# Weights stored block by block, tokens loaded first, and the third output weight piece placed and multiplied otherwise

**Profile.** One profiled execution on the slowest core, in us unless ns is written; L12 is line 12 of the kernel. 1 busy time (PEld: TensorE's weight loads), 2 busy tenths in 40 slices (PEclk: granted clock), 3 DMA queues, 4 the chain that ended last, 5 costly groups with the idle time before them and its releaser, 6 DMA issues.

```text
span 806.3 us, 14618 instructions; the slowest of 8 cores (745.3 to 806.3 us)
## 1 busy us (share of the span) xinstructions
PE 689.6 (86%) x4852; PEld 399.4 (50%) x4852; DVE 482.6 (60%) x926; ACT 440.6 (55%) x932; POOL 138.4 (17%) x108
## 2 busy tenths in 40 slices
PE   2379998998859898999997879889897999898993
PEld 0244444566636654444575656535644554463551
DVE  4845767764358857749842378744543673561584
ACT  2625586522267664554532568469545548854552
POOL 3000101211044410101110234202005511010000
PEclk9999999999988999999998979999999999999998
DMA  8997974799581008926977450049644006485022
GB/s 190 237 148 141 195 97 54 90 130 149 125 117 22 2 6 100 125 32 80 121 122 137 112 85 2 1 56 168 146 80 53 1 2 82 78 188 179 1 106 107
DMA packets 102363, 77.98 MB, mean 97 GB/s; under 512 B 3753, under 2 KB 97611, under 8 KB 102284
## 3 DMA queue, kind: packets, MB, share of 16 engines
q0 software_dynamic: 82240, 45.88, 45.2%
q1 hardware_dynamic: 20044, 31.10, 11.4%
HBM read 101.87 MB, written 20.97 MB: 152 GB/s over the span
## 4 chain that ended last, share of the span: by engine, by line
PE 55%; DVE 16%; ACT 12%; DMA 8%; issue 7%; DVEq 0%; SPq 0%; ACTq 0%; POOLq 0%
PE pball L1234 12%; PE pball L877 11%; PE pball L1009 10%; PE pball L1100 7%; DVE sb_region L2274 4%; PE pball L1190 3%; ACT sb_region L1831 3%; DMA ndk<-sb_ring 2%; PE pball L709 2%; ACT sb_region L1834 2%; DVE sb_region L2277 2%; PE pball L1132 2%; DMA sb_wbuf<-ev_w_in 2%; DMA sb_wbuf<-od_w_in 2%; ACT sb_region L1868 2%
## 5 line engine op out<-in xcount | busy, mean ns | idle before, releaser
L1912 ACT ACTIVATE sb_region<-pball 128x1024 bf16<-128x1024 f32 x64 | 63.3, 1016 | 35.4 <-PE pball L1132 35.4
L1009 PE MATMUL pball<-sb_region,sb_wbuf 128*128 128x512 bf16 x320 | 75.3, 385 | 5.3 <-DMA sb_wbuf<-ev_w_in 4.9
L1009 PE MATMUL pball<-sb_hT,sb_wbuf 128*128 128x512 bf16 x320 | 74.5, 382 | 4.4 <-DMA sb_wbuf<-ev_w_in 2.9
L1902 ACT COPY sb_ring<-pball 128x256 f32<-128x256 f32 x80 | 29.7, 373 | 56.0 <-PE pball L1100 20.1
L2187 DVE SCALAR_TENSOR_TENSOR sb_region<-sb_region,sb_vA 128x1024 f32<-128x1024 f32 x24 | 30.8, 1284 | 36.5 <-ACT sb_region L1762 36.5
L1009 PEld LDWEIGHTS pball<-sb_region,sb_wbuf 128*128 128x128 bf16 x320 | 30.7, 99 | 40.5 <-issue 7.6
L1234 PE MATMUL pball<-sb_wide,sb_ybuf 128*128 128x256 bf16 (+1 forms) x256 | 49.4, 340 | 1.2 <-DVE sb_ybuf L2595 0.9
L1009 PEld LDWEIGHTS pball<-sb_hT,sb_wbuf 128*128 128x128 bf16 x320 | 30.5, 98 | 39.2 <-issue 5.9
L1190 PE MATMUL pball<-sb_region 128*128 128x130 bf16 x512 | 38.6, 233 | 11.1 <-DVE sb_ring L2564 10.6
L2274 DVE TENSOR_TENSOR sb_region<-sb_region,sb_spec 128x1024 bf16<-128x1024 bf16 x64 | 40.0, 686 | 12.3 <-ACT sb_region L1811 10.2
L1706 ACT ACTIVATE sb_ring<-sb_x 128x1024 bf16<-128x1024 f32 (+1 forms) x32 | 33.2, 1036 | 23.8 <-DVE sb_x L2634 18.7
(11 more groups left out here) (214 smaller groups left out, 1512.7 us busy)
## 6 DMA issues: line engine op xcount, KB each, us to landing
sb_wbuf<-ev_w_in POOLq DMA_DIRECT2D x20, 512.0 KB, 9.6
sb_x<-xp SPq DMA_DIRECT2D x16, 512.0 KB, 8.8
y_p<-sb_x SPq DMA_DIRECT2D x16, 512.0 KB, 3.8
sb_wbuf<-od_w_in POOLq DMA_DIRECT2D x14, 512.0 KB, 7.0
sb_ring<-ev_w_in POOLq DMA_DIRECT2D x12, 512.0 KB, 8.5
sb_x<-w_mod POOLq DMA_DIRECT2D x4, 1024.0 KB, 33.7
sb_modw<-w_mod POOLq DMA_DIRECT2D x8, 512.0 KB, 6.9
sb_ring<-w_mod POOLq DMA_DIRECT2D x8, 512.0 KB, 6.6
```

Of the source, the lines that this page charges most:

```text
L1009: mm = te.matmul(pb[b], wb[:, kc, c2 * 128:(c2 + 1) * 128], HT(*a.tag)[:, kc, tb * 512:(tb + 1) * 512], start=(kc == 0), stop=(kc == 7))
L1912: ac.activation(E[i % 8], pball[:, b * 512:(b + 2) * 512], AF.Exp, scale=a.scale).then_inc(*done("att_act", (a.tag, "E", i)))
```

**Old kernel.**

- time, median of 3 runs: 813.67 us (812.76 to 816.83)
- profiled execution, its own time: 807.66 us
- its span on the slowest core, core 7: 806.3 us
- spans of the odd cores (prompts): 805.8 to 806.3 us
- spans of the even cores (latents): 745.3 to 752.3 us
- granted TensorE clock, mean of core 7: 0.964
- busy: TensorE, VectorE, ScalarE, GpSimd: 86%, 60%, 55%, 17%
- DMA software queue, share of the 16 engines: 45.88 MB, 45.2%
- DMA hardware queue, share of the 16 engines: 31.10 MB, 11.4%
- DMA packets under 2 KB: 97611 of 102363

**Reference program.**

```python
def adaln_in(x, g, mod):
    shift, scale, gate = jnp.split(mod[:, None, :], 3, axis=-1)
    return rms_norm(x, g) * (1 + scale) + shift, gate

def reference(...):
    ...
    for layer in range(DEPTH):
        j = layer // 2
        hp, gate_p = adaln_in(xp, norm_g[layer], cond_ctx @ w_mod[layer] + b_mod[layer])
        hs, gate_s = adaln_in(xs, norm_g[layer], cond_lat @ w_mod[layer] + b_mod[layer])
        if layer % 2 == 0:
            ...
            # even_mixer: h @ w_in (1024 x 4096); Hyena long convolution on 512 channels and
            # differential attention on 512; concatenate(y_a, y_b) @ w_out (1024 x 1024)
            out_p, (kp, vp) = even_mixer(hp, None, None, None, filt_p, lam, lam_init, ...)
            out_s, _ = even_mixer(hs, cache_diff_k[:, j], cache_diff_v[:, j], rope_df, filt_s, ...)
        else:
            # odd_mixer: h @ w_in (1024 x 2560); grouped-query attention; (o * silu(g)) @ w_out
            out_p, (kp, vp) = odd_mixer(hp, None, None, None, ...)
            out_s, _ = odd_mixer(hs, cache_gqa_k[:, j], cache_gqa_v[:, j], rope_gq, ...)
        xp = xp + gate_p * out_p
        xs = xs + gate_s * out_s
    y_prompt = rms_norm(xp, final_g)
    y_sample = rms_norm(xs, final_g)
```

**Patch.** The host now hands the five large weight matrices over block by block: each block of 256 (or 512) columns is one array in which a partition's eight rows lie one behind the other, so that a load reads 8 KB (or 16 KB) per partition in one run where it read eight runs of 1 KB (or 2 KB). On the prompts cores the first load of modulation weights waits until token tile 4 has landed, and the front's list is reordered. The third output weight piece of layer 0 stays where it was for group P, and its multiply is done in four quarters at later places; for group Q it goes to another buffer (`spec`), is loaded at block 5 of the projection, and is multiplied there in two parts. In layer 1 the gate row is copied at step 24 of group P's projection and not at step 6.

```diff
-    d_wmod = din("w_mod", [2, D, 3 * D])
-    d_evin = din("ev_w_in", [D, 4096])
-    d_evout = din("ev_w_out", [D, D])
-    d_odin = din("od_w_in", [D, 2560])
-    d_odout = din("od_w_out", [D, D])
+    d_wmod = din("w_mod_first", [4, 128, 8, 512])
+    d_wlate = din("w_mod_late", [16, 128, 8, 256])
+    d_evin = din("ev_w_in", [16, 128, 8, 256])
+    d_evout = din("ev_w_out", [2, 128, 8, 512])
+    d_odin = din("od_w_in", [10, 128, 8, 256])
+    d_odout = din("od_w_out", [2, 128, 8, 512])
...
                     return [(0, 256, wide[:, 0:2048].rearrange("p (a b) -> p a b", a=8)),
-                            (256, 256, RV(36992, [8, 256], BF16)), (512, 512, HT(g, l)[:, :, 512:1024])]
+                            (256, 256, RV(36992, [8, 256], BF16)),
+                            (512, 512, HT(g, l)[:, :, 512:1024] if g == "P" else
+                             spec.rearrange("p (a two) b -> p a (two b)", two=2))]
...
-                FRONT = [("S", 0), ("S", 1), ("S", 2), ("X", 0), ("M", 0), ("S", 4), ("X", 2), ("X", 4), ("M", 1), ("X", 6),
-                         ("S", 3), ("M", 2), ("M", 3), ("H", 0)]
+                FRONT = [("S", 0), ("S", 1), ("S", 2), ("X", 0), ("X", 2), ("S", 4), ("X", 4), ("X", 6), ("S", 3), ("M", 0),
+                         ("M", 1), ("M", 2), ("M", 3), ("H", 0)]
...
                         yield "V", at_unit[u], 0
+                        if back and self.g == "P" and u == 2:
+                            yield "D", 3, 0
...
                         yield "F", u, 0
+                        if back and self.g == "P" and u == 1:
+                            yield "D", 0, 0
...
-                        if back and u < 2:
-                            yield "D", u, 0
+                        if back and self.g == "P" and u == 1:
+                            yield "D", 1, 0
+                            yield "D", 2, 0
...
-                        if g == "P" and at == (18 if l == 0 else 6):
+                        if g == "P" and at == (18 if l == 0 else 24):
                             gate(g, l)
...
-                    gp.dma_start(out=w_of[W_BUFFER[n]][:], in_=w2d[:, c0:c0 + 256].rearrange("(kk p) c -> p kk c", p=128)
-                                 ).then_inc(*done(f"wb{W_BUFFER[n]}", n, 16))
+                    gp.dma_start(out=w_of[W_BUFFER[n]][:], in_=blocks[blk]).then_inc(*done(f"wb{W_BUFFER[n]}", n, 16))
...
                 def first_fill(f):
+                    if role == "prompts" and f == 0:
+                        pool.wait_ge("ld_x4", "P")
...
-                    gp.dma_start(out=first_w[f], in_=d_wmod[0][:, f * 512:f * 512 + 512].rearrange(
-                        "(kk p) c -> p kk c", p=128)).then_inc(*done(f"mb{f}", "all", 16))
+                    gp.dma_start(out=first_w[f], in_=d_wmod[f]).then_inc(*done(f"mb{f}", "all", 16))
...
+                                if (g, l) == ("Q", 0):
+                                    out_fill(g, l, 2)
...
-                        elif l == 0:
+                        elif (g, l) == ("P", 0):
                             out_fill(g, l, 2)
...
-                    pieces = [] if s else [0, 1] if g == "P" else [1] if l == 0 else []
+                    pieces = [] if s else [0, 1] if g == "P" else [1, 2] if l == 0 else []
...
                         elif what == "D":
-                            fold_gate(g, l, 2, i)
+                            fold_gate(g, l, 2, i, 4)
...
+    blocks = lambda w, n: np.ascontiguousarray(w.reshape(8, 128, -1, n).transpose(2, 1, 0, 3))
```

More of the change, by code:

```diff
@@ L1318, in gpsimd_program, with fill @@
                 fills = [0]
-                def fill(w2d, c0):
+                def fill(blocks, blk):
                     n = fills[0]
@@ L1334, in mod_fill @@
                         pool.wait_ge("filt_pe" if j == 0 else "filt_dve", ("tap", 1, 0 if j == 0 else 7))
-                    l, b = LATE_MOD[j]
-                    gp.dma_start(out=modw[j % nmw], in_=d_wmod[l][:, b * 256:b * 256 + 256].rearrange(
-                        "(kk p) c -> p kk c", p=128)).then_inc(*done(f"mw{j % nmw}", j, 16))
+                    gp.dma_start(out=modw[j % nmw], in_=d_wlate[j]).then_inc(*done(f"mw{j % nmw}", j, 16))
                 def first_fill(f):
+                    if role == "prompts" and f == 0:
+                        pool.wait_ge("ld_x4", "P")
                     if role == "latents" and f >= 2:
                         pool.wait_ge("mod_pe", (0, 2 * (f - 2)))
-                    gp.dma_start(out=first_w[f], in_=d_wmod[0][:, f * 512:f * 512 + 512].rearrange(
-                        "(kk p) c -> p kk c", p=128)).then_inc(*done(f"mb{f}", "all", 16))
+                    gp.dma_start(out=first_w[f], in_=d_wmod[f]).then_inc(*done(f"mb{f}", "all", 16))
                 def out_fill(g, l, j):
                     c0, n, w = out_w(g, l)[j]
-                    gp.dma_start(out=w, in_=(d_evout if l == 0 else d_odout)[:, c0:c0 + n].rearrange(
-                        "(kk p) c -> p kk c", p=128)).then_inc(*done(f"wo{j}", (g, l), 16))
+                    gp.dma_start(out=w, in_=(d_evout if l == 0 else d_odout)[
+                        c0 // 512][:, :, c0 % 512:c0 % 512 + n]).then_inc(*done(f"wo{j}", (g, l), 16))
                 def scaled_tiles(g, l):
@@ L1395, in gpsimd_program @@
                                     ends(pool, ("P", 0, "att"), ("P", 0, "wout"))
-                                fill(d_evin, blk * 256)
+                                fill(d_evin, blk)
                                 if g == "S" and blk % 2 == 1:
@@ L1408, in gpsimd_program @@
                                     mod_fill(j)
-                        base = 2048 if l == 0 else 0
+                        base = 8 if l == 0 else 0
                         for blk in range(8 if l == 0 else 10):
@@ L1436, in gpsimd_program @@
                                 col = (0, 1, 2, 6, 3, 4, 7, 5)[blk] if l == 0 else blk
-                            fill(d_evin if l == 0 else d_odin, base + col * 256)
+                            fill(d_evin if l == 0 else d_odin, base + col)
                         if g == "S" or l == 0:
@@ L2618, in gate, with fold_gate @@
                             *done("gate_dve", (l, "bc", half)))
-                def fold_gate(g, l, j, part):
+                def fold_gate(g, l, j, part, parts=2):
                     c0, n, w = out_w(g, l)[j]
@@ L2624, in fold_gate @@
                     dve.wait_ge("gate_dve", (l, "bc", c0 // 512))
-                    w = w[:, 4 * part:4 * part + 4, :]
-                    ve.tensor_tensor(w, w, gate_bc[:, c0:c0 + n].unsqueeze(1).to_broadcast([128, 4, n]), ALU.mult).then_inc(
+                    kk = 8 // parts
+                    w = w[:, kk * part:kk * part + kk, :]
+                    ve.tensor_tensor(w, w, gate_bc[:, c0:c0 + n].unsqueeze(1).to_broadcast([128, kk, n]), ALU.mult).then_inc(
                         *done("gate_dve", folded(g, l, j)))
@@ L2848, in make_in_maps @@
     consts = _core_consts()
+    blocks = lambda w, n: np.ascontiguousarray(w.reshape(8, 128, -1, n).transpose(2, 1, 0, 3))
     shared = {
-        "w_mod": I["w_mod"], "ev_w_in": I["ev_w_in"][0], "ev_w_out": I["ev_w_out"][0],
-        "od_w_in": I["od_w_in"][0], "od_w_out": I["od_w_out"][0],
+        "w_mod_first": blocks(I["w_mod"][0][:, 0:2048], 512),
+        "w_mod_late": np.concatenate([blocks(I["w_mod"][0][:, 2048:], 256), blocks(I["w_mod"][1], 256)]),
+        "ev_w_in": blocks(I["ev_w_in"][0], 256), "ev_w_out": blocks(I["ev_w_out"][0], 512),
+        "od_w_in": blocks(I["od_w_in"][0], 256), "od_w_out": blocks(I["od_w_out"][0], 512),
         "hy_w1": I["hy_w1"][0], "hy_w2": I["hy_w2"][0], "hy_w3": I["hy_w3"][0],
```

**Estimate beforehand.** The prompts cores were taken as slowest, TensorE busy for 86% of the span and the front a good part of the rest; 5 + 3 + 3 + 3 = 14 us, about 12 trusted, so 813.7 - 12 gives 802 us, range 794 to 811.

**Effect.** Change in run time: -0.8%.

The changed kernel takes 806.63 us, median of 4 (805.83 to 808.56). Beside it the kernel before took 815.25 us, median of 4. The ratio is 0.992, with a 95% interval of 0.9894 to 0.9946: 0.8% faster, some 6.5 us of 813.7.

The account below looks back on a forecast made before the run.

Parts of the forecast that it names:

- The front is worth 5 us: Prompts cores, before the first input projection at 55.95 us: tokens loaded ahead of modulation weights make the front 5 us less.
- tokens-first order: Front: tokens go first, modulation weights held until the fifth tile lands, estimated at 16 to 20 us; front 5 us less.
- A block lands in about 6 us instead of 9.6, worth 3 us of waits: Weight loads: longer runs bring a 512 KB block from 9.6 to about 6 us; 3 us off TensorE's waits for weights.
- Group P's attention gives 3 us by the later multiplies: First prompt group's attention: multiplying the third output piece later takes about 3 us off the path.
- The wait that I had priced: First prompt group's attention: TensorE idle 3.77 us behind VectorE's wait for and multiply of the third output piece; about 3 us.
- Group Q gives another 3 us: Second prompt group: the third output piece's multiplies move into the projection, for about 3 us.
- The strongest way to the other side: Front: modulation weights land up to 14 us later, only the attentions' 6 us return, 822 us; slower by over 0.5%: 0.08.
- The later gate row: Gate row copied later: worth under 1 us, none of it counted in the sum.

**Why the prediction was right on the side and wrong on the size.**

The forecast was 802 us, a gain of 12 us; the change gave 0.8%, about 6.5 us. The time lay within the range of 794 to 811 us, but the gain was near half of the forecast. **The main cause of the measured gain is the block layout of the weights: it makes the stages behind the front 4 to 8 us shorter, and the wait that puts the tokens first keeps it from making the front 21 us longer.** With these two parts alone the kernel took 806.54 us, ratio 0.9918 (0.9892 to 0.9944), as good as the whole change with 0.992; with everything but the layout it took 808.84 us, ratio 0.9978 (0.996 to 0.9996). The 8 us are of the kernel with the layout alone; with the wait added, or with the first loads plain, the traces show 4 us. Moving group Q's third output piece costs 5.8 us of its stage again in the traces.

- **"The front is worth 5 us" failed.** The projection starts at 55.2 us where it started at 55.4, as a mean of the prompts cores. I read ScalarE's waits for tokens, 3.2 us in three of them, as waits of the front. They were off its path: in the chain of waits of the kernel before there is no DMA between 27 and 56 us, only VectorE's norms, taps and copies and TensorE's products between them. The new order did bring the last taps 3.4 us forward on core 7 (44.2 us for 47.6), and lost it again behind them: the tap matmuls took 6.6 us for 4.2, and four modulation products stood at the end where two did (3.40 us for 1.59). The first of the two losses is TensorE's clock and not the order: its 512-column matmuls start 0.43 us apart on core 7 up to 60.4 us, and 0.22 us apart behind it. Cores 1, 3 and 7 all took these 6.6 us, and their clock records begin, with a rise to the full clock, only at 60.5 to 60.9 us; core 5 has that rise at 45.5 us, took 4.3 us for the same matmuls, and started its projection at 53.8 us. In the kernel before the rise came on all four cores at 48.6 to 49.4 us. So the two fronts of 55.4 and 55.2 us differ by the clock too: on core 5, where it rose early in both, the front is 53.8 us for 55.3, and 1.5 us is what the new order is seen to give.

- **What the wait is for I had the wrong way round.** I took the tokens-first order as a gain in its own right. It is what the layout needs: with the layout alone the kernel took 824.27 us, ratio 1.0153 (1.0131 to 1.0175), and its front 76.3 us. The weights' packets write 8 KB there for 1 KB, and beside them a token tile lands in a median of 17.7 us for 8.8. With only the four first loads back in the plain layout, 3584 more packets for the same bytes, the tile takes 7.7 us and the front 57.2 us. The Trainium skill, "DMA: Bandwidth & Descriptors", section "Queues, rings and completion order", states that each DMA engine serves the queues that have work in turn and drains a whole packet of one before it switches; a packet there is a bundle of descriptors, while the profile counts each run of bytes that is written. These runs agree in that the queue with the longer runs got the larger share; how the turns go inside an engine no trace here shows.

- **"A block lands in about 6 us instead of 9.6, worth 3 us of waits": right in kind, but half of what it gave was no wait.** A block takes 7.3 us. The layout alone shortens group P's transform and projection stage from 105.0 to 101.1 us and group Q's from 101.0 to 98.7, so 6.2 us in these two. As a mean of the prompts cores, TensorE's direct waits for weights in the two fell from 7.9 to 3.0 us, while those behind the stores of new keys and values rose from 2.9 to 4.3 us, so that its whole idle time fell by 3.2 us. The rest is its clock, which the forecast did not count: the lower level took 1.3 us of the two stages where it took 5.1 us (a stage's length times the share of the clock not granted in it). That these engines are held for 34.1% of the span and no longer 45.2% shows the room.

- **"Group P's attention gives 3 us by the later multiplies": the stage is 2.1 us shorter (67.7 to 65.6 us), but the cause is not settled.** The layout alone, with the multiplies where they were, has 65.5 us; the later quarters with the old layout have 67.0; two other kernels with the layout and the old places have 67.4 and 68.1. The scatter of this stage between kernels is as large as the effect. The wait that I had priced did shrink: TensorE's idle time ahead of the first transposes of the normalised outputs went from 3.77 to 1.92 us on core 7, and with the layout alone to 1.16. As a mean of the cores, TensorE's waits for the normalisation went from 3.7 to 1.0 us over the stage, and to 1.2 us with the later quarters in the old layout. But there the lower clock took 9.0 us of the stage where it took 7.3, and most of the gain was gone.

- **"Group Q gives another 3 us" failed, with the sign reversed.** I priced the move by the multiplies that leave attention, and not by the 1 MB load that enters the projection, while new keys are being stored. Group Q's attention stayed at 67.0 us and its projection stage went from 101.0 to 104.7 us. With that piece put back, all else as changed, the stage is 98.9 us: the move costs 5.8 us there. It does so only with the large packets, 8 KB in the new buffer: the same move with the plain layout gives 100.8 us. The chain is a store of new keys that lands late (a median of 9.6 us on core 3 for those issued behind the load, 6.0 with the piece put back, 5.5 with the move in the plain layout), ScalarE waiting for its buffer (12.0 us, 7.2 with the piece put back), TensorE waiting behind it (4.2 us for 0.8), and then matmuls at a granted clock of 0.85 until it recovers. What this is worth in the whole time the timing left open: 803.48 us, ratio 0.9903 (0.9866 to 0.9939), overlaps the changed kernel's interval.

- **The strongest way to the other side, late modulation weights ending the front up to 14 us later, did not come.** They start 15 us later and land in 20.5 us instead of 33.7, as they no longer share the engines with the tokens; they do that in the plain layout too (19.9 us). The real danger was the opposite one: tokens starved by the weights.

- **The later gate row,** which I had counted as nothing, shows no gain: layer 1 takes 270.5 us for 269.2, other kernels with the old place lie at 269.1 to 270.2, and others with the later place at 269.1 to 270.5.

**What to carry to other kernels.**

A layout that makes loads cheaper also makes them stronger rivals: when the packets of one DMA queue grow, check what small and urgent transfers share its engines, and hold the bulk back behind them with a wait, or leave just the first bulk loads in small packets. Price a moved load by what is in flight where it lands, not only by the wait it leaves behind. And before a wait for data is counted as a gain, look whether the chain of waits goes through it; here it ran through VectorE and TensorE. Where two traces are compared by stage, hold the durations of like matmuls side by side first: a clock that rose later can hide what a new order gained.

**What the runs showed of the hardware.**

- In these runs the packet size decided how two queues shared the same full DMA engines. With 512 packets of 8 KB in place of 4096 of 1 KB for the four first loads, those loads went from 33.4 to 18.6 us and the token tiles beside them from 7.7 to 17.7 us, at the same bytes and the same order of issue. So it went for a load of 1 MB among the stores of new keys: on core 3 the stores issued behind it landed in a median of 9.6 us with the load in 8 KB packets and 5.5 us with it in 1 KB packets, all weights in the old layout then, and in 6.0 us without it.
- A weight block that reads 8 KB per partition in one run lands in 7.3 us where eight runs of 1 KB took 9.6 us. The four first loads, when they have the engines more to themselves, gain nothing from it: 20.5 us in runs of 16 KB, 19.9 us in runs of 2 KB.
- GpSimd's part of a casting load shrinks with the number of packets. Four first loads took 3.54 us to issue before and 2.17 us after.
- TensorE's clock in the front differs between cores that run the same program. In the changed kernel the last tap matmuls took 6.6 us on cores 1, 3 and 7 and 4.3 us on core 5; core 5's clock record begins with the rise at 45.5 us, the others' at 60.5 to 60.9 us. The profile's rows print 1.00 for the stretch ahead of a core's first record, and the matmuls contradict it. On core 7 of the changed kernel the projection's first matmuls of 512 columns start 0.43 us apart up to 60.4 us and 0.22 us apart behind it. In the kernel before they start 0.43 us apart where the granted clock is recorded as 0.50 (55.6 to 59.0 us), and 0.22 us apart at 1.00: so core 7 ran the taps at the lower of the two levels (1.2 and 2.4 GHz).
- The late rise is not tied to the new order. With the layout and the first loads plain the list is the old one and the taps start when they did before, and all four cores took 6.6 us for them. What decides when the clock rises no run here shows.
